# Dilated sample attention with four key strips on four column groups of the array

### What is the reference?

```python
# branch A, sample tokens: 3 head groups (window, dilation), 4 heads of 64 each
A_GROUPS = ((128, 1), (512, 4), (2048, 16))
for g, (win, dil) in enumerate(A_GROUPS):
    # keys: every dil-th row of cached window g and of the 8 new tokens of the sequence
    o, lse, kb, vb = dilated_sample_group(qa[:, :, sl], ka[:, :, sl], va[:, :, sl],
                                          buf[:, :, 0], buf[:, :, 1], dil, win // dil, win)
    outs.append(o); lses.append(lse)
alpha = softmax(stack(lses), axis=0)          # groups merged per head by their softmax denominators
a_out = sum(alpha[..., None] * stack(outs))
...
ga, gb, gc = split(sigmoid(h @ wgate), 3)     # merge of the branches
m = ga * (a_out @ wba) + gb * (b_out @ wbb) + gc * (c_out @ wbc)
x = x + m @ wout
```

### Which lines change?

In branch A the keys of one sequence are laid out as four strips of 512 columns: group 1, the two halves of group 2, and group 0 together with the new keys of all three groups. Each strip's 32 query rows go to their own 32 output partitions, so one PSUM bank holds 128 x 512 scores. Mask, maximum, exponential (straight from PSUM) and transposes run once on 128 x 512. Each strip keeps its own maximum, its own sum and its own 32 x 256 output; after the eighth sequence these are weighed against each other and merged in one product. The probabilities are no longer divided by their sum before the values. Keys are loaded and released strip by strip; values have two buffers, the second in weight slots 2 and 3, so of the merge's weights only two units are loaded ahead of branch A. In the merge every gate comes ahead of its branch, the gates of A run beside the end of branch A, VectorE multiplies straight from PSUM, and the pages of branch C start loading when branch A's merged output is done. The top-k rounds are spread anew. The sample attention of branch C keeps its instructions; only its slices are now constants.

```diff
-TOPK_ROUNDS = (11, 2, 1, (2, 3), 3)
...
+TOPK_ROUNDS = (11, 2, 1, 6, 5)
...
+A_STRIPS = ((1, 1), (5, 2), (9, 2))
+A_LOADS = ((0, 1), (1, 5), (5, 9), (9, 13))
+A_TURNS = 7
+SAMPLE_JOBS = NB
...
+                def load_a(b, s, buf, i, sem):
+                    t0, t1 = A_LOADS[i]
+                    if i == 0:
+                        src = a["cache_a_kv0"][bass.ds(l, 1), bass.ds(b, 1), :, s].rearrange("o b (n p) h d -> p (o b n) (h d)", p=P)
+                    elif i == 1:
+                        src = a["cache_a_kv1"][bass.ds(l, 1), bass.ds(b, 1), :, s].rearrange("o b (n p) h d -> p (o b n) (h d)", p=P)
+                    else:
+                        src = a["cache_a_kv2"][bass.ds(l, 1), bass.ds(b, 1), :, s].rearrange(
+                            "o b (i r) h d -> i (o b r) (h d)", r=16)[:, 4 * (i - 2):4 * (i - 1), :]
+                    sp.dma_start(buf[:, t0:t1, :], src).then_inc(sem.sem, 16)
+                def load_a_keys(b):
+                    for i in range(4):
+                        if b:
+                            sp.wait_ge(a_kturned.sem, a_kturned.at(l, A_TURNS * (b - 1) + 1 + 2 * i))
+                            alone(sp)
+                        load_a(b, 0, kbuf3, i, ak_in[i])
                 def load_a_values(b):
-                    sp.wait_ge(sj_out.sem, sj_out.at(l, 0) + b)
-                    alone(sp)
-                    load_a(b, 1, vbuf3, av_in)
+                    if b >= 2:
+                        sp.wait_ge(a_out.sem, a_out.at(l, b - 1))
+                        alone(sp)
+                    if b == 1:
+                        sp.wait_ge(b_ready.sem, b_ready.at(l, 12))
+                        alone(sp)
+                    for i in range(4):
+                        load_a(b, 1, vbufs[b % 2], i, av_in)
                 sp.wait_ge(ip_ready.sem, ip_ready.at(l, 16))
                 alone(sp)
-                load_a(0, 0, kbuf3, ak_in)
-                for b in range(0, NB - 1):
-                    sp.wait_ge(sj_kturned.sem, sj_kturned.at(l, 4) + b * 4)
-                    alone(sp)
-                    load_a(b + 1, 0, kbuf3, ak_in)
+                load_a_keys(0)
+                load_a_values(0)
+                for b in range(1, NB):
+                    load_a_keys(b)
                     load_a_values(b)
-                load_a_values(NB - 1)
+                sp.wait_ge(a_out.sem, a_out.at(l, NB))
+                for n in range(2, SLOTS):
+                    load(POST + n, post[n])
...
-                pool.wait_ge(sj_out.sem, sj_out.at(l, NB))
+                pool.wait_ge(a_done.sem, a_done.at(l, 1))
...
+                def a_sample():
+                    def keys_turn(b):
+                        for i in range(A_TURNS):
+                            n = A_TURNS * b + i
+                            if i == 0 or i % 2:
+                                load = (i + 1) // 2
+                                pe.wait_ge(ak_in[load].sem, ak_in[load].at(l, 16 * (b + 1)))
+                            if n >= 4:
+                                pe.wait_ge(a_kT.sem, a_kT.at(l, n - 3))
+                            if i == 0:
+                                for j in range(2):
+                                    last = tr(bank(4 + n % 4, P, at=j * P), kbuf3[:, 0, j * P:(j + 1) * P], ident)
+                            else:
+                                t0, j = A_STRIPS[(i - 1) // 2][0], (i - 1) % 2
+                                for t in range(4):
+                                    last = tr(bank(4 + n % 4, P, at=t * P), kbuf3[:, t0 + t, j * P:(j + 1) * P], ident)
+                            last.then_inc(a_kturned.sem, 1)
+                    def scores(b):
+                        pe.wait_ge(a_q.sem, a_q.at(l, b + 1))
+                        pe.wait_ge(a_kT.sem, a_kT.at(l, A_TURNS * (b + 1)))
+                        if b:
+                            pe.wait_ge(a_exp.sem, a_exp.at(l, b))
+                        def q(g, j):
+                            return qA[:, (b % 2) * 192 + (2 * g + j) * 32:(b % 2) * 192 + (2 * g + j + 1) * 32]
+                        def near(g, j):
+                            return mm(ps[96:128, P * (g + 1):P * (g + 1) + NSAMP], q(g, j), kaT3[:, 2 * g + j, NPROMPT:T],
+                                      start=(j == 0), stop=(j == 1))
+                        for j in range(2):
+                            for c in range(3):
+                                mm(ps[32 * c:32 * c + 32, 0:512], q(A_STRIPS[c][1], j), aK[:, 256 + (2 * c + j) * 512:256 + (2 * c + j) * 512 + 512],
+                                   start=(j == 0), stop=(j == 1))
+                            if j == 0:
+                                for jj in range(2):
+                                    mm(ps[96:128, 0:P], q(0, jj), aK[:, jj * P:(jj + 1) * P], start=(jj == 0), stop=(jj == 1))
+                                near(0, 0)
+                                near(0, 1)
+                            else:
+                                for g in range(1, 3):
+                                    near(g, 0)
+                                    last = near(g, 1)
+                        last.then_inc(a_scores.sem, 1)
+                    def turn_probs(b):
+                        pe.wait_ge(a_exp.sem, a_exp.at(l, b + 1))
+                        for k in range(4):
+                            last = tr(bank(1, P, at=k * P), aP[:, k * P:(k + 1) * P], ident)
+                        last.then_inc(a_turned.sem, 1)
+                    def values(b):
+                        pe.wait_ge(a_pT.sem, a_pT.at(l, b + 1))
+                        pe.wait_ge(av_in.sem, av_in.at(l, 64 * (b + 1)))
+                        if b >= 2:
+                            pe.wait_ge(a_taken.sem, a_taken.at(l, b - 1))
+                        buf = vbufs[b % 2]
+                        for k in range(4):
+                            for c in range(4):
+                                if c < 3:
+                                    v = buf[:, A_STRIPS[c][0] + k, :]
+                                else:
+                                    v = buf[:, 0, :] if k == 0 else va3[:, 2, (k - 1) * 256:k * 256]
+                                last = mm(bank(2 + b % 2, 256)[32 * c:32 * c + 32, :], aPT[:, k * P + 32 * c:k * P + 32 * c + 32], v,
+                                          start=(k == 0), stop=(k == 3))
+                        last.then_inc(a_out.sem, 1)
+                    keys_turn(0)
+                    scores(0)
+                    for b in range(NB):
+                        if b + 1 < NB:
+                            keys_turn(b + 1)
+                        turn_probs(b)
+                        if b + 1 < NB:
+                            scores(b + 1)
+                        values(b)
+                    pe.wait_ge(a_stats.sem, a_stats.at(l, 1))
+                    tr(bank(4, P, NB), a_max_of, ident)
+                    tr(bank(4, P, NB, at=P), a_sum_of, ident).then_inc(a_apart.sem, 1)
+                def a_weights():
+                    pe.wait_ge(a_share.sem, a_share.at(l, 1))
+                    tr(bank(5, NB), a_e, ident[0:NB, 0:NB]).then_inc(a_shared.sem, 1)
+                def a_mix_rows():
+                    pe.wait_ge(a_mixer.sem, a_mixer.at(l, 1))
+                    for b in range(NB):
+                        for j in range(2):
+                            last = mm(bank(6, 16, at=b * 32 + j * 16), rows_of[b][:, j * P:(j + 1) * P],
+                                      a_mix[:, b * 32 + j * 16:b * 32 + j * 16 + 16], start=True, stop=True)
+                    last.then_inc(a_mixed.sem, 1)
...
+                a_sample()
+                pe.wait_ge(a_taken.sem, a_taken.at(l, NB))
+                merge(0, 0, 4)
+                a_weights()
+                merge(0, 4, 5)
+                a_mix_rows()
+                merge(0, 5, KD)
+                pe.wait_ge(a_done.sem, a_done.at(l, 1))
+                merge(1)
+                merge(2)
+                merge(3)
+                pe.wait_ge(branch_taken.sem, branch_taken.at(l, 2 * KD))
+                pe.wait_ge(chosenS.sem, chosenS.at(l, 1))
+                alone(pe)
+                c_sample()
...
+                def a_sample():
...
+                    for i in range(A_TURNS):
+                        keys(0, i)
+                    for b in range(NB):
+                        for i in range(A_TURNS if b + 1 < NB else 0):
+                            keys(b + 1, i)
+                            if i == 3:
+                                soften(b)
+                        if b + 1 == NB:
+                            soften(b)
+                        act.wait_ge(a_turned.sem, a_turned.at(l, b + 1))
+                        copy(aPT, bank(1)).then_inc(a_pT.sem, 1)
+                    act.wait_ge(a_weight.sem, a_weight.at(l, 1))
+                    fn(a_w, a_w, ACT.Exp, scale=SCALE).then_inc(a_weighed.sem, 1)
+                def soften(b):
```

(223 more changed lines are left out.)

306 lines of the change are left out of this document (84 added, 222 removed).

### What does the profiler show before the change?

How to read it: one execution, slowest core, us unless ns; L and a number is a source line. 1 busy time by engine, 2 the same in 40 slices (tenths; PEclk the granted TensorE clock), 3 DMA queues, 4 the chain that set the end, 5 groups by cost and what they waited for, 6 DMA issues and landing times.

```text
span 2686.8 us, 28637 instructions
## 1 busy us (share of the span) xinstructions
PE 2479.6 (92%) x10398; PEld 1651.4 (61%) x10398; DVE 1044.5 (39%) x1876; ACT 487.2 (18%) x996; POOL 281.7 (10%) x532
## 2 busy tenths in 40 slices
PE   7978999998989899999999998999988898999998
PEld 4755567654447466667667664776544565576766
DVE  2111366755656442211111124767555664412110
ACT  1000221123221232100000003211323113311000
POOL 3430000000001120000243000000000202200000
PEclk9999999988999887999999999999999997889999
DMA  5475337373435341143546631673555443322342
GB/s 162 154 242 147 99 134 275 116 251 128 153 114 176 99 121 48 63 155 115 142 137 229 191 97 68 214 273 119 178 172 170 136 134 95 95 79 82 122 141 67
DMA packets 317942, 382.31 MB, mean 142 GB/s; under 512 B 23901, under 2 KB 300966, under 8 KB 316138
## 3 DMA queue, kind: packets, MB, share of 16 engines
q1 hardware_dynamic: 292290, 257.40, 30.9%
q0 software_dynamic: 19712, 118.79, 12.7%
q10 hardware_dynamic: 5800, 4.30, 0.5%
HBM read 374.80 MB, written 92.91 MB: 174 GB/s over the span
## 4 chain that ended last, share of the span: by engine, by line
PE 86%; DVE 6%; DMA 4%; issue 2%; ACT 2%; SPq 0%; DVEq 0%; ACTq 0%
PE ps L640 46%; PE ps L691 10%; PE ps L916 4%; PE ps L920 4%; PE ps L879 3%; PE ps L888 3%; PE ps L853 2%; PE ps L856 2%; PE ps L906 1%; DMA ring<-in_ffn_wd 1%; PE ps L797 1%; PE ps L733 1%; PE ps L743 1%; ACT pT L1023 1%; PE ps L828 1%
## 5 line engine op out<-in xcount | busy, mean ns | idle before, releaser
L640 PE MATMUL ps<-h,ring 128*128 128x320 f32 x3200 | 872.3, 435 | 15.6 <-issue 7.7
L640 PEld LDWEIGHTS ps<-h,ring 128*128 128x128 f32 x3200 | 612.1, 191 | 273.4 <-issue 19.5
L640 PE MATMUL ps<-area,ring 128*128 128x320 f32 x1280 | 348.3, 435 | 27.5 <-DMA ring<-in_ffn_wd 18.2
L691 PE MATMUL ps<-ring,h 128*128 128x256 f32 (+3 forms) x1440 | 316.6, 379 | 9.7 <-DVE h L1324 7.0
L640 PEld LDWEIGHTS ps<-area,ring 128*128 128x128 f32 x1280 | 243.7, 191 | 131.7 <-DMA ring<-in_ffn_wd 18.7
L691 PEld LDWEIGHTS ps<-ring,h 128*128 128x128 f32 (+1 forms) x1440 | 240.5, 175 | 80.2 <-issue 21.1
L1334 DVE TENSOR_TENSOR silu<-ps,rs 128x320 f32<-128x320 f32 x64 | 31.5, 492 | 464.4 <-PE ps L640 464.4
L373 POOL DMA_DIRECT2D area<-in_cache_c_idx x256 | 137.2, 536 | 471.8 <-issue 452.9
L390 POOL DMA_DIRECT2D area<-in_cache_c_kv x176 | 97.9, 556 | 727.1 <-issue 727.1
L1023 ACT ACTIVATE kT<-ps 128x512 f32<-128x512 f32 (+3 forms) x248 | 126.1, 544 | 194.2 <-PE ps L856 118.1
L1455 DVE MAX8 best<-area 64x8 f32<-64x2112 f32 x64 | 150.4, 2350 | 3.7 <-DVE area L1457 2.9
(11 more groups left out here) (189 smaller groups left out, 2055.7 us busy)
## 6 DMA issues: line engine op xcount, KB each, us to landing
out_s_a_kv<-in_cache_a_kv POOLq DMA_DIRECT2D x64, 1020.0 KB, 8.7
ring<-in_w_in SPq DMA_DIRECT2D x80, 512.0 KB, 4.8
ring<-in_ffn_wg SPq DMA_DIRECT2D x64, 512.0 KB, 4.6
ring<-in_ffn_wu SPq DMA_DIRECT2D x64, 512.0 KB, 7.1
ring<-in_ffn_wd SPq DMA_DIRECT2D x64, 512.0 KB, 5.3
area<-in_cache_a_kv SPq DMA_DIRECT2D x32, 1024.0 KB, 6.4
ring<-in_w_gate SPq DMA_DIRECT2D x48, 512.0 KB, 4.6
area<-in_cache_c_kv POOLq DMA_DIRECT2D x176, 128.0 KB, 2.8
```

Source lines behind the costliest of these rows:

```text
L640: last = mm(bank(b, T), w[:, j, c0:c0 + P], rhs[:, j, :], start=(j == 0), stop=(j == k - 1))
L691: last = mm(dst, h3[:, k, t0:t0 + rows], w[:, k, :], start=(k == 0), stop=(k == KD - 1))
```

### How long did it take before?

| | before |
|---|---|
| median of 3 runs | 2707.2 us (2707.04 to 2713.23) |
| the profiled execution's own time | 2688.5 us |
| its span | 2686.8 us |
| PE busy | 2479.6 us (92%) |
| DVE busy | 1044.5 us (39%) |
| ACT busy | 487.2 us (18%) |
| DMA, mean over the span | 142 GB/s |

### What happened to the run time?

Faster: a run takes 7.4% less time than it did.

| | before | after |
|---|---|---|
| median | 2707.1 us (4 runs, 2702.9 to 2713.2) | 2505.3 us (4 runs, 2497.6 to 2510.3) |
| ratio, after to before | | 0.9264, 95% interval 0.924 to 0.9289 |
| span of the profiled execution | 2686.8 us | 2502.9 us |
| TensorE busy | 2479.6 us | 2309.5 us |
| VectorE busy | 1044.5 us | 977.5 us |

The kernel became about 202 us faster by the medians and 184 us by the two spans. The difference between these two figures lies in the kernel before, whose profiled execution (2688.5 us) was one of its quickest; its other executions reach 2713 us.

The account below looks back on a forecast made before the run. It took TensorE to bound branch A, then the key and value loads. Per layer, 179 us became 90 us; less about 7 us, 8 us and a few for clock, 71 us remained: 2707 to 2565 us, range 2525 to 2635 us.

Parts of the forecast that it names:

- TensorE falls to about 9 us per sequence: Branch A: scores and values each fall to about 2 us with column groups side by side, key transposes stay at 3.5 us.
- the loads become the limit: Branch A: loading keys and values takes 10.4 us per sequence at 330 GB/s; the stage takes 90 instead of 179 us.
- the end of branch A and the merges cost 15 us per layer: After branch A: weighing and mixing add about 7 us of TensorE, waits around the merges about 8 us.
- about 7 us of TensorE: End of branch A: the TensorE time of weighing and mixing, set against the gain in each layer.
- about 8 us: Around the merges: some added waits, set against the gain in each layer.
- a lower clock takes 3 us per layer: In the waits: a lower granted clock takes a few us, bringing the gain from 74 to 71 us per layer.
- The rivals: In branch A: the strip-wise loads and second value buffer, or the shorter softmax and new merge, made the gain; no chance given.
- the forecast of 142 us: Whole kernel: the gain in two layers, 71 us in each, from 2707 to 2565 us.

### Why was the prediction right about the mechanism and too small in the gain?

**The main cause.** The kernel became faster because the scores and values of branch A, 32 output rows each, now run on four column groups of the array at once. With every such product put back on the whole array, and all else as changed, the kernel took 2639.1 us; with the column groups it takes 2505.3 us. That is 134 us, and branch A holds it (152.5 against 84.0 us in a layer). The gain comes only because a second value buffer lets the loads follow: with one buffer, and the column groups still there, it took 2623.6 us. The values on four column groups became 2.9 times as fast (7.09 to 2.43 us). The Trainium skill, "TensorE: Matmul & The Clock Gate", Part 3, Measured speedup vs the span model, gives 2.38 times for three column tiles; no run here used three.

**That TensorE falls to about 9 us per sequence: right, and even a little less.** Scores fell from 6.95 to 1.92 us and values from 7.09 to 2.43 us. TensorE was busy for 7.7 us per sequence (38.65 us in five); with fewer bytes to load, a whole sequence took 8.28 us.

**That the loads become the limit: right, its price a little high.** The prediction took 10.4 us per sequence from a rate of 330 GB/s, and 11 us with some slack. The full queue gave 345 GB/s and 9.95 us, and TensorE's work ran beside it. With 7 of 13 tiles loaded for six of eight sequences the kernel fell by another 20.5 us, which shows the limit. Branch A with its start and end took 84 us (620.43 to 704.39), not 90 us. The Trainium skill, "DMA: Bandwidth & Descriptors", Specifications, gives about 358 GB/s as the limit from HBM to one core; the 345 GB/s measured lie close to it, but no run here shows what bounds the rate.

**That the end of branch A and the merges cost 15 us per layer: wrong, and the step that failed.** The prediction set "about 7 us of TensorE" for weighing and mixing and "about 8 us" of waits against the gain. Measured, they came to 0.8 us in layer 0. The rows of TensorE (PE) from the merges to branch C, start and length in us with the wait and what ended it (DVE is VectorE) in brackets, are these, of the kernel before and then of the kernel after:

```profile
798.04 8.85 PE L640 MATMUL ps<-aT,ring 128*128 128x320 f32 x32 [0.50 <-issue]
...
897.06 1.79 PE L856 MATMUL ps<-cf,area 128*128 128x128 f32 x8 [4.04 <-DVE outS L1661]
```

```profile
704.39 17.49 PE L683 MATMUL ps<-h,ring 128*128 128x320 f32 x64
...
726.38 1.41 PE L968 MATMUL ps<-scratch,y 128*128 128x16 f32 x12
...
729.87 13.17 PE L683 MATMUL ps<-h,ring 128*128 128x320 f32 x48
...
804.23 1.07 PE L985 MATMUL ps<-cf,area 128*128 128x128 f32 x8 [0.90 <-DVE area L1748]
```

From the first product of the merges to branch C the time was 99.0 us before (798.04 to 897.06) and 99.8 us after (704.39 to 804.23). TensorE's busy time in it grew from 95.0 to 98.9 us, by 3.9 us and not 7 us; the mixing is 3.5 us of that (726.38 to 729.87), and the weighing runs on VectorE and ScalarE beside the gates, which now come first. The waits did not grow by 8 us but fell from 4.04 to 0.90 us. Before, TensorE waited ahead of branch C for the comparison that ends the sample top-k, which stood on VectorE behind the last step of the merge; now that comparison runs at 777.81 us, ahead of the merge of B, and what is left is a wait for the last merge step. The weights and pages that come later caused no wait in this stretch. In layer 1 the stretch went from 99.0 to 101.5 us, so even there only 2.5 us were lost.

**That a lower clock takes 3 us per layer: too much.** The mean granted clock of branch A was 0.95 before and 0.96 after; beside waits for keys of at most about 1.3 us each it stayed at 1.00 over five sequences. In layer 1, 48 matmul instructions of the merges took 14.86 us at a mean granted clock of 0.88 (a mixture of 1.2 and 2.4 GHz), where they took 13.17 us at 1.00 in layer 0; these 1.7 us are most of the 2.5 us lost there.

By layer 0 these terms make 46 us of the miss of 60 us: 6 us in branch A, 14 us in the merges and 3 us of clock, twice. From the forecast of 142 us they lead to 188 us; the spans show 184 us. The medians show 202 us, and no term of the prediction holds the other 14 us. The profiled execution of the kernel before took 2688.5 us, its median is 2707.1 us. In another session its executions went from 2688.5 us at a mean granted clock of 0.947 to 2713.1 us at 0.935, the slower the lower the clock; that the median of 2707.1 us has the same cause is likely and not shown, since the clocks of those executions were not recorded. Why the clock differs from run to run is open.

**The rivals.** The release of the keys strip by strip is worth little: with the keys given back as a whole the kernel took 2511.4 us (2504.8 to 2515.2). All the other parts together (the one-pass softmax, the fewer transposes, the new merge, and the loads by strips with the second value buffer) hold the 54 us between the kernel without column groups (2639.1 us) and the kernel before (2692.8 us in the same session). The traces put nearly all of these into branch A, which took 152 us in a layer without column groups and 179 us before; which part holds how much was not tried.

### What carries over to other kernels?

Where a product has only 32 output rows, independent strips can be laid on different output partitions. Here that cut the values of a sequence from 7.09 to 2.43 us, and it also let mask, maximum and exponential run once over 128 rows. Before counting that gain, divide the bytes of a step by the rate of a full queue, read from a busy stretch: that was the new pace here (9.95 us), and without the second value buffer it was missed by far (19.6 us). Price an added piece at a stage's end by the engine time that it needs (3.9 us here), and look which waits of that stage the change takes away (4.04 to 0.90 us), before adding waits on top.

### What did the runs show of the hardware?

Products wanting different column groups need not stand next to each other. With all products of three strips issued ahead of the fourth, the fourth strip's first product started 0.04 us after the first of all, and the scores took 1.93 us, where they took 1.92 us round the strips. With eight instructions in a row for one strip the overlap was partly lost (4.5 us against 2.43 us). The Trainium skill, "TensorE: Matmul & The Clock Gate", Part 3, The mechanism, says that matmuls start and end strictly in program order; the starts in this trace do not agree with it.

The loads of keys and values gave 345 GB/s with the DMA share at 1.08. A stretch in which TensorE waited over 8 us in every sequence was granted a mean clock of 0.74 instead of 1.00.
